# The first modulation weights as f32 halves converted on the chip, the second x load later, and new engine orders in a two-layer recurrence backbone

## The edit

The four modulation weights of layer 0 are loaded as eight f32 halves, into the space of hT, ogT and the later x buffers, and seven halves are converted to bf16 by VectorE and one (5) by ScalarE. The load of x of quarter 0 moves behind the first projection weight, and its squares, roots and norms move from the fixed start into the lists. GpSimd waits for the conversions before it issues x of quarter 1. Some small tables are computed later in the start. The matmuls of one output bank run own products first, then the state terms, with one start flag for the bank. The lists of all four engines are new; only their first lines are shown.

```diff
 ORDER = {
     "PE": """
-        h04 h06 h05 h03 h01 h02 h07 h00 h24 h25 h21 h26 h22 h20 h27 b00 h23 a00 a02 v04 g020 b02 v05 g000 q00 v00 h12 h14 h13 h15 h16 h17 h11 h10 g100 a10 q01
...
+        h24 h26 h20 h22 h21 h25 h23 h27 a02 h01 b02 h03 h05 h02 h04 v04 h07 q02 h06 h00 g020 b12 h13 b00 a00 g100 h15 S0210 h12 h16 h14 v05 h11 h17 g000 T021
+        h10 a12 q00 a01 m10 T020 b01 K021 v02 g110 a11 q01 a10 S0200 b10 K020 q10 q12 S0000 T000 g010 b11 O020 S0100 T010 m11 v01 T011 v03 v00 K011 T001 v12
...
     "ACT": """
-        h06 h04 h02 h00 h24 h20 h22 b00 h26 a00 L001 L000 s5 s7 s6 v04 s4 v05 e1 a02 b02 g000 q00 g020 v00 h12 h14 h16 h10 g100 X000 L020 L021 X001 b01 a01
...
+        h20 h26 h24 s0 s1 s3 s2 h22 e0 s4 s6 s5 s7 e1 a02 b02 L021 h02 h04 v04 h00 h06 L020 X021 q02 g020 a00 b12 b00 g100 X020 h16 h12 L000 L121 h14 v05 L001
+        A02 h10 g000 T021 a01 a12 q00 b01 X000 v02 L010 T020 L120 L011 X001 X010 q01 g110 a10 a11 L110 X011 L100 b10 q12 T000 q10 b11 g010 O020 T010 L111 X120
...
     "DVE": """
-        h05 h01 h03 h07 h21 h27 h25 h23 X000 c5 c6 c4 c7 X001 h17 h13 h11 h15 M000 X020 M001 S0000 X011 M011 X021 X010 S0010 X101 M020 X100 X111 M010 M021
...
+        h25 h27 h21 h23 c1 c0 c2 c3 h01 h03 h05 c7 c5 c6 c4 X021 h07 h13 X020 M021 S0210 h15 M020 h17 h11 X001 X000 K021 X121 m10 M000 X010 X011 M010 K020
...
+        ogT_rows = ogT[:, :, :].rearrange("p k t -> p (k t)").bitcast(F32)
+        ada_f = [hT_rows[:, 2048 * i:2048 * (i + 1)] for i in range(3)] + [ogT_rows[:, 2048 * i:2048 * (i + 1)] for i in range(3)] + \
+            [at(86112 + 8192 * i, 2048) for i in range(2)]
...
-        first_blocks = [4 * q + j for q in QORD[:2] for j in range(4)]
+        first_blocks = [4 * q + j for q in QORD[:1] for j in range(4)]
...
                 for cg in range(4):
-                    pe.wait_ge(*ld_m0[cg].end())
+                    pe.wait_ge(*d_ca.at({0: 1, 1: 3, 2: 4, 3: 7}[cg]))
+                    if cg == 2:
+                        pe.wait_ge(*a_ca.at(5))
                     columns(O[cg // 2][:, (cg % 2) * 24:(cg % 2) * 24 + 24], ada0[cg]).then_inc(*p_m0.up(cg))
...
+                sums = []
...
-                    turn = own + terms if j % 2 == 0 else terms + own
-                    for t, (st, r) in enumerate(turn):
-                        mm = eng.matmul(out, lhsT=st, rhs=r, start=t == 0, stop=t == len(turn) - 1)
+                    sums.append((out, own, terms))
+                for out, own, terms in sums:
+                    for t, (st, r) in enumerate(own):
+                        mm = eng.matmul(out, lhsT=st, rhs=r, start=t == 0 and out is sums[0][0], stop=False)
+                for out, own, terms in sums:
+                    for t, (st, r) in enumerate(terms):
+                        mm = eng.matmul(out, lhsT=st, rhs=r, start=False, stop=t == len(terms) - 1 and out is sums[3][0])
                 mm.then_inc(*p_o0.up(e))
...
+            def ada_half(i):
+                act.wait_ge(*ld_m0[i].end())
+                eng.copy(out=flat(ada0[i // 2])[:, 2048 * (i % 2):2048 * (i % 2 + 1)], in_=ada_f[i]).then_inc(*a_ca.up(i))
+
+            def tables():
...
-                for q in QORD[:2]:
+                act.wait_ge(*d_set.at("cst"))
...
             setup()
             norm0()
+            ada_half(5)
+            tables()
...
+            def ada_half(i):
+                dve.wait_ge(*ld_m0[i].end())
+                eng.tensor_scalar(out=flat(ada0[i // 2])[:, 2048 * (i % 2):2048 * (i % 2 + 1)], in0=ada_f[i], scalar1=1.0, scalar2=None,
+                                  op0=ALU.mult).then_inc(*d_ca.up(i))
...
             setup()
-            retention_tables()
+            for i in range(4):
+                ada_half(i)
             for b in first_blocks:
                 normed_x(b)
+            for i in (4, 6, 7):
+                ada_half(i)
+            bounds()
+            retention_tables()
             adaln0()
+            retention_flags()
             handlers = {"c": normed0, "h": modulate0, "X": scans0, "M": decayed0, "K": chain0, "S": mask0, "O": gated0, "J": gated_out, "Y": residual, "N": normed1, "H": modulate1}
             for e in plan["DVE"]:
...
             def load_m0(cg):
-                eng.dma_start(out=flat(ada0[cg]), in_=ada_w_d[0, cg]).then_inc(*ld_m0[cg].up("a"))
+                for hf in range(2):
+                    eng.dma_start(out=ada_f[2 * cg + hf], in_=ada_w_d[0, cg, :, 2048 * hf:2048 * (hf + 1)]).then_inc(*ld_m0[2 * cg + hf].up("a"))
...
             load_x(QORD[0])
-            load_x(QORD[1])
             for cg in range(4):
                 load_m0(cg)
             load_h0(0)
+            load_x(QORD[1])
             load_v0(0)
+            setup()
+            pool.wait_ge(*d_ca.end())
             load_x(QORD[2])
             load_h0(1)
             load_v0(1)
             eng.dma_start(out=flat(Wl), in_=w_low_d).then_inc(*ld_l.up("l"))
-            setup()
             handlers = {"E": ends0, "C": keys0, "A": gains0, "B": flagged0, "K": states0, "R": scaled0}
             for e in plan["POOL"]:
```

More of the change, by code:

```diff
@@ L103 @@
     "PE": """
-        h04 h06 h05 h03 h01 h02 h07 h00 h24 h25 h21 h26 h22 h20 h27 b00 h23 a00 a02 v04 g020 b02 v05 g000 q00 v00 h12 h14 h13 h15 h16 h17 h11 h10 g100 a10 q01
-        b01 a01 v03 S0000 b10 T001 v01 b11 q02 v02 S0010 l42 T000 l41 T011 S0110 m10 g010 q10 K000 a12 b12 a11 K011 T010 S0100 T020 K001 v13 v10 K010 K020 q12
-        g110 O000 q11 S0210 S0200 T021 l40 O010 g120 b21 K021 T100 R010 a21 K100 v14 T111 O020 m11 T110 a20 S1100 S1110 v15 R000 S1000 q22 K110 b20 a22 b22
-        K111 T101 g200 q21 S1210 K101 S1010 T120 S1200 m12 q20 O110 b31 T121 v12 K120 K121 T211 v11 O100 S2110 g210 g220 S2100 a30 T210 a31 T201 R110 T200
@@ new lines @@
+        h10 a12 q00 a01 m10 T020 b01 K021 v02 g110 a11 q01 a10 S0200 b10 K020 q10 q12 S0000 T000 g010 b11 O020 S0100 T010 m11 v01 T011 v03 v00 K011 T001 v12
+        K000 R020 S0010 S1200 K001 K010 a22 S0110 T120 g120 q11 O000 a20 O010 v10 S1000 T100 T111 v11 S1110 R010 b22 b21 K100 b20 K120 m12 T110 a21 T101 q21
+        K111 S1010 g210 g220 T121 K110 S1100 R000 v15 K101 b31 q20 O110 v13 q22 S1210 O100 q31 K121 T211 a31 S2110 a32 O120 T210 a30 S2000 T200 v14 K211 m13
+        v24 K200 S2100 R120 K210 R110 R100 g200 g310 b30 T220 g300 b32 S2200 K220 T221 v20 S2210 g320 K221 T201 q32 K201 O210 S2010 q30 l42 O220 O200 v25
@@ new lines @@
+        S3200 T311 T320 y42 R210 g400 S3110 g420 S3210 T321 k41 K311 l41 z42 K320 K321 l40 q41 q42 S3000 z41 y40 T300 S3010 R220 z40 T310 S3100 k42 T301 g410
+        K300 k40 v23 K301 y52 y41 K310 O320 v21 q40 R200 z52 T420 g421 v30 O300 v34 O310 k52 v33 R320 q52 S4210 S4201 S4200 g401 T421 v22 S4000 S4211 K420
+        g411 T401 S4001 T400 T411 K421 y50 v35 S4011 K411 v31 R300 T410 K401 R310 S4110 z51 q51 K400 S4101 z50 k51 y51 S4100 O420 O421 S4111 S4010 g520 g521
+        v32 S5211 T521 K410 R420 S5200 O400 q50 R400 T520 k50 O410 O411 m04 S5201 R410 O401 R421 S5210 g511 g510 K521 T511 K520 S5001 S5010 T501 S5110 R401
@@ L116 @@
+        g501 g500 T500 K511 S5111 K501 R411 m05 O520 S5000 O521 n11 R521 K500 n01 R520 n10 T510 S5011 S5101 n00 S5100 K510 O501 O500 J80 J81 J91 R500 R501 J90
+        Ja1 Ja0 O510 Jb0 Jb1 O511 J00 J01 J11 R510 H21 J10 J21 J20 R511 H25 H26 J30 H23 H20 J31 J41 J40 J51 H22 J50 J61 H03 J60 J70 J71 H04 H00 H01 H07 H06
+        H27 H02 H24 H13 H17 H15 H14 H16 H11 H10 H05 H12
     """,
     "ACT": """
-        h06 h04 h02 h00 h24 h20 h22 b00 h26 a00 L001 L000 s5 s7 s6 v04 s4 v05 e1 a02 b02 g000 q00 g020 v00 h12 h14 h16 h10 g100 X000 L020 L021 X001 b01 a01
@@ L119 @@
[L119 to L126, removed]
@@ L127 @@
-        O501 R500 R501 Ya Y9 O510 Yb O511 R510 n01 Y0 R511 Y1 Y2 H22 Y3 Y4 Y5 H20 H04 Y6 H26 H00 Y7 H24 H02 H06 H14 H10 H16 H12
+        h20 h26 h24 s0 s1 s3 s2 h22 e0 s4 s6 s5 s7 e1 a02 b02 L021 h02 h04 v04 h00 h06 L020 X021 q02 g020 a00 b12 b00 g100 X020 h16 h12 L000 L121 h14 v05 L001
+        A02 h10 g000 T021 a01 a12 q00 b01 X000 v02 L010 T020 L120 L011 X001 X010 q01 g110 a10 a11 L110 X011 L100 b10 q12 T000 q10 b11 g010 O020 T010 L111 X120
+        v03 T011 A00 v01 L101 v00 T001 R020 v12 X100 X111 a22 q11 O000 T120 a20 g120 X110 O010 v10 T100 L220 L200 X101 A10 v11 T111 A12 X121 R010 b20 b22 b21
@@ new lines @@
+        L201 L211 T110 q21 T101 a21 g210 g220 R000 T121 L210 X211 L221 O110 v15 X210 v13 q20 q22 O100 b31 q31 L311 A20 X200 X220 T211 a31 T210 O120 a32 a30
+        T200 X221 v14 L320 v24 L300 L310 R120 R110 X201 R100 T220 A22 g310 g200 b32 g300 b30 L321 T221 L301 v20 T201 X311 g320 O210 q32 q30 X320 l42 O220 O200
+        X321 X310 T311 v25 R210 y42 T320 A30 g400 T321 g420 A32 k41 X300 X301 z42 l40 L420 q41 l41 L421 q42 y40 z41 z40 T300 L401 T310 R220 X420 T301 k42 g410
+        L400 k40 v23 y41 L411 y52 O320 X421 q40 v21 R200 L410 g421 A42 O300 T420 z52 X400 v30 O310 v33 v34 R320 X401 L521 k52 q52 T421 X410 X411 g401 v22 T401
@@ L128 @@
```

(55 more changed lines are left out.)

## The computation

```python
for l in range(DEPTH):                      # DEPTH = 2, D_MODEL = 1024
    sh, sc, g = split(silu(cond) @ ada_w[l] + ada_b[l], 3)
    h = rms_norm(x, norm_w[l]) * (1.0 + sc) + sh
    if l % 2 == 0:                          # layer 0
        p = h @ w_in                        # 1024 x 4128
        # HGRN2 (4 heads) | GLA (4 heads): chunked scans forward and backward
        out = (group_rms_norm(o) * silu(gates)) @ w_out
    else:                                   # layer 1: retention, 8 heads
        out = odd_mixer(h, ...)
    x = x + g * out
y = rms_norm(x, final_norm_w)
```

## Where the time went without the edit

| | |
|---|---|
| median of 3 | 686.96 us |
| the profiled execution's own time | 683.67 us |
| its span on the slowest core | 682.1 us |
| PE busy | 601.9 us (88%) |
| ScalarE busy | 475.1 us (70%) |
| VectorE busy | 444.6 us (65%) |
| GpSimd busy | 246.2 us (36%) |
| first modulated chunk on ScalarE | 49.50 us |
| first projection matmul | 54.19 us |

### Profiler output for the unedited kernel

How to read it: one execution, slowest core, us unless ns; L and a number is a source line. 1 busy time by engine, 2 the same in 40 slices (tenths; PEclk the granted TensorE clock), 3 DMA queues, 4 the chain that set the end, 5 groups by cost and what they waited for, 6 DMA issues and landing times.

```text
span 682.1 us, 14136 instructions; the slowest of 8 cores (676.4 to 682.1 us)
## 1 busy us (share of the span) xinstructions
PE 601.9 (88%) x4528; PEld 357.4 (52%) x4528; DVE 444.6 (65%) x777; ACT 475.1 (70%) x839; POOL 246.2 (36%) x302
## 2 busy tenths in 40 slices
PE   0029999989999999999997699999999999998895
PEld 0026566647665765544543456665656656455442
DVE  0304667679889888976785842655647566566876
ACT  2608998989999987764652814767667685667685
POOL 6000318537375655325410003042331423404374
PEclk9999999999999999997998799999999999998998
DMA  8999508740653323527789394221517226235544
GB/s 233 192 169 227 101 1 127 114 94 15 126 104 86 56 63 52 100 48 201 211 252 228 111 151 78 56 48 55 113 36 147 47 55 109 57 100 166 190 168 180
DMA packets 41796, 79.56 MB, mean 117 GB/s; under 512 B 3534, under 2 KB 28778, under 8 KB 38908
## 3 DMA queue, kind: packets, MB, share of 16 engines
q0 software_dynamic: 7408, 40.16, 32.7%
q1 hardware_dynamic: 34316, 38.50, 18.1%
HBM read 90.47 MB, written 22.04 MB: 165 GB/s over the span
## 4 chain that ended last, share of the span: by engine, by line
PE 71%; DMA 10%; DVE 8%; issue 5%; ACT 5%; POOL 1%; DVEq 0%; ACTq 0%; SPq 0%; POOLq 0%
PE P L622 20%; DMA mem<-ada_w 6%; PE P L799 6%; PE S L622 5%; PE O L622 4%; PE P L753 4%; DMA mem<-x 3%; PE Y L622 2%; PE Y L753 2%; PE O L638 2%; PE X L622 2%; PE O L893 2%; PE X L753 2%; PE Y L859 2%; PE S L871 2%
## 5 line engine op out<-in xcount | busy, mean ns | idle before, releaser
L622 PE MATMUL P<-hT,mem 128*128 128x512 bf16 x688 | 162.2, 383 | 3.4 <-ACT mem L1209 2.0
L622 PEld LDWEIGHTS P<-hT,mem 128*128 128x128 bf16 x688 | 66.1, 99 | 77.9 <-issue 10.0
L1910 POOL TENSOR_TENSOR mem<-mem 128x512 bf16<-128x512 f32 x24 | 27.7, 1156 | 138.6 <-ACT mem L1248 132.2
L1807 POOL TENSOR_TENSOR xe<-mem,zero 128x8 f32<-128x8 f32 x36 | 11.8, 334 | 110.0 <-DVE mem L1468 109.7
L1630 DVE TENSOR_TENSOR mem<-P,mem 128x512 bf16<-128x512 f32 x32 | 21.9, 683 | 40.9 <-PE P L622 40.9
L1468 DVE TENSOR_TENSOR_SCAN mem<-consts_sb,mem 128x516 f32<-128x516 f32 x36 | 46.0, 1276 | 3.7
L799 PE MATMUL P<-mem,hT 128*128 128x256 bf16 x384 | 45.3, 273 | 0.2 <-DVE mem L1633 0.2
L799 PEld LDWEIGHTS P<-mem,hT 128*128 128x128 bf16 x384 | 37.5, 98 | 5.3 <-issue 0.5
L1880 POOL TENSOR_TENSOR ogT<-ogT,mem 128x512 bf16<-128x512 bf16 x24 | 30.6, 1282 | 26.4 <-ACT mem L1159 26.2
L1652 DVE TENSOR_TENSOR mem<-S,mem 128x512 bf16<-128x512 f32 x48 | 32.7, 684 | 11.3 <-PE S L871 11.2
L1005 ACT ACTIVATE mem<-mem 128x1024 bf16<-128x1024 f32 x17 | 17.9, 1054 | 30.7 <-DVE mem L1562 29.0
(11 more groups left out here) (394 smaller groups left out, 1531.4 us busy)
## 6 DMA issues: line engine op xcount, KB each, us to landing
mem<-ada_w POOLq DMA_DIRECT2D x12, 1024.0 KB, 13.0
y<-mem SPq DMA_DIRECT2D x14, 512.0 KB, 6.2
mem<-x POOLq DMA_DIRECT2D x3, 2048.0 KB, 18.9
mem<-w_h POOLq DMA_DIRECT2D x6, 1024.0 KB, 10.2
mem<-x SPq DMA_DIRECT2D x12, 512.0 KB, 5.9
mem<-w_h POOLq DMA_DIRECT2D x8, 768.0 KB, 8.7
mem<-w_v POOLq DMA_DIRECT2D x8, 512.0 KB, 8.9
mem<-w_o POOLq DMA_DIRECT2D x4, 1024.0 KB, 12.0
```

What stands on the lines that cost most here:

```text
L622: mm = eng.matmul(bank[:, :], lhsT=W[:, kc, c0:c0 + 128], rhs=hT[:, kc, tok0:tok0 + 512], start=kc == 0, stop=kc == 7)
L1910: eng.tensor_tensor(out=rs1, in0=r1[n % 2], in1=gates(h)[:, p * 512:(p + 1) * 512], op=ALU.mult).then_inc(*g_w.up((h, p)))
```

## On the chip

New time over old: 1.0122, so slower.

The changed kernel takes 693.9 us (median of 4, 692.68 to 695.62) against 685.86 us before (median of 4, the three of the table and one more): 1.0122 times, 95% interval 1.0085 to 1.0158. It is 8.0 us slower. Its cores also lie further apart than before: 679.7 to 694.1 us in the profiled execution, where they lay within 676.4 to 682.1.

What follows compares the result with a forecast made beforehand. It took the start as bound by one in-order load queue, and by TensorE from the first projection on. 686.96 + 9.4 lost - 2 given back = 694.4 us, 8 times in 10 between 685 and 701.

Steps and rivals of the forecast that it cites:

- f32 loads make nothing shorter: Layer 0 modulation weights: cast loads already read 344 GB/s, f32 loads moved 305; only the order moves, modulation about 5 us sooner.
- x of quarter 0 lands at 54 us, h22 waits for its squares, the first projection starts at 59 instead of 54.2 us: Kernel start: late x and ScalarE's four squares, 1.06 us each, ahead of h22 delay the first projection to about 59 us.
- The bank of a02, the first projection group, is free at 69.3 us: ScalarE's list squares the x landing at 63.8 us before evicting a02, so its bank is free only at about 69.3 us.
- 9.4 us of projection work lost: TensorE until that bank is free: five projection groups of 1.73 us and three transposes fewer done than before, 9.4 us.
- 2 us given back: TensorE idles only 7 us between 130 and 250 us; the new order was credited with recovering 2 of them.

## Looking back

### Why the prediction had the time, and where its reasons fell short

The change made the kernel 8.0 us slower (693.9 against 685.86 us), and the forecast was 694.4 us. The main cause is the set of new engine lists. Put alone into the kernel before, with its cast loads and its early x, they took 694.45 us, 1.0126 times before; all the rest of the change, without the lists and with x in its old place, took 685.08 us, 0.9979 times. The forecast had named the lists, but together with the late x, and that half of the reason is wrong. That the sum came out within 0.5 us is in part luck: two of its terms were off, in opposite directions.

- **"f32 loads make nothing shorter."** Right to within 0.3 us a weight: the f32 stretches read 311 to 336 GB/s, the cast ones 344, the four weights are used 6.3 us apart where it was 6.6, and conversion of the last half takes 1.23 us. Modulation starts 4.6 us sooner (44.88 against 49.50), where 5 were forecast, because one x load less lies ahead of it.
- **"x of quarter 0 lands at 54 us, h22 waits for its squares, the first projection starts at 59 instead of 54.2 us."** (h22 is a chunk of quarter 2 that ScalarE modulates and every projection of that quarter needs.) All of it is in the trace: x at 53.4 us, h22 at 57.54 us, the projection at 58.69 us. As a cause it falls: with x early and the lists alone, the first projection started between 53.95 and 57.66 us, and the kernel was as slow.
- **"The bank of a02, the first projection group, is free at 69.3 us."** Its eviction began at 70.99 us and TensorE went on at 71.73; I had left out a table load of 1.28 us and counted x of quarter 1 a microsecond early.
- **"9.4 us of projection work lost."** About right in size: between 50 and 100 us TensorE is busy 38.1 us on the mean of the eight cores and 48.5 before, so some 10 us less. Some of what is left runs at the lower clock, which the forecast did not count: over the whole span the slowest core keeps TensorE busy 609.2 us for the matmuls that took 601.9 before, at a mean granted clock of 0.963 instead of 0.977. With the lists alone it is 610.1 us, so this too comes with the lists.
- **"2 us given back."** This term was too small, and a second cost was missing, and the two errors nearly cancelled. Layer 1 started 2.7 us later than before (mean of four cores, 391.6 against 388.9 us), so some 7 us had come back by then on those. On the other four, the slowest core among them, it started 9.1 us later. What sets these apart is a wait that the forecast did not have: the new GpSimd list issues weight loads at 200.7, 204.4, 211.5 and 213.8 us, around two 64 KB loads of scan states at 210 us. These took 18.1 us to land on core 3 and 5.2 us on core 0. With two of the weight loads moved behind them they landed in 2.0 to 3.2 us on every core, and the kernel took 690.31 us, 3.6 us less. The time is that of the slowest core, so a wait that strikes only some cores is paid all the same: the slowest gained, while the mean span of the eight hardly moved (686.2 and 686.0 us over four executions each).

The Trainium skill, DMA: Bandwidth & Descriptors, Queues, rings and completion order, says that each DMA engine takes turns between its queues packet by packet; from that one would expect a small load beside large ones to land early. The trace bears this out on four cores (5.2 to 6.3 us) and not on the other four (16.9 to 18.6 us), and the measurement decides. What held the load on those four was not isolated.

**What stays open.** With that wait gone, 0.6% remain over before (690.31 us), and they belong to the lists too: the lists alone without the wait took 1.0103 times before (1.007 to 1.0135), and with it 1.0126. The intervals of those two overlap, so what the wait costs is shown in the changed kernel only. The obvious reading is the idle TensorE around 60 to 72 us: with the lists alone ScalarE stood idle for 10.55 us, the last 5.6 of them with a finished group waiting, since its list had the squares of a later x first. Three rearrangements filled this gap and none was faster. With the evictions first but the squares 6 us late the changed kernel took 700.82 us. With the lists alone, that wait gone and the squares nearly in time it took 1.0144 of before. With eleven projection groups ahead of all steps that need late loads TensorE ran without a gap from 60 to 80 us on the slowest core, and idled between 80 and 91 us instead; 1.0102, the same as without the edit (1.0103). So filling one gap moved it to the next wait. The place is known better than the cause: between 100 and 300 us TensorE is busy 191 to 196 us on every core of all these kernels and 191 to 194 before, so the busy time that is missing is that of 50 to 100 us (41.6 to 43.0 us in the last rearrangement, 47.7 to 49.1 before). Which steps set the pace there, the scans, exponentials or state steps of the first pair, was not isolated. Nor was the late x of quarter 0 run with the lists of before.

### What to carry to other kernels

A new order that comes with new loads is a change of its own: run it alone, with the old loads, before crediting or blaming the loads. A gap of one engine in fixed lists is not yet a cost: fill it in a run, and look where the next one opens. And look at each core: a small load that others wait for is better issued ahead of bulk loads, since the time is that of the slowest core, and in each of the three traces with this GpSimd list four or five of the eight cores met the long wait.

### What the runs showed of the hardware

TensorE's granted clock fell after waits that the kernel before doesn't have. On core 3 of the changed kernel a projection group at 72.11 us, behind a wait of 4.50 us, took 3.62 us for its 8 matmuls. Groups of this kind took 1.89 us before: 1.2 GHz instead of 2.4. Two stretches around it, and under them 50 to 60 us on core 1, where the first group of 8 took 3.57 us after a wait of 12.06 us:

```profile
70.00:80.00 10.00, 8.27 (x38) 4.12 (x39) 4.88 (x7) 9.27 (x14) 2.27 (x4) 0.67 0.72 122
...
71.50:75.50 4.00, 3.77 (x12) 1.59 (x13) 2.00 (x4) 3.86 (x6) 0.53 (x1) 0.50 0.29 55
...
50.00:60.00 10.00, 1.51 (x4) 0.58 (x5) 1.36 (x3) 5.32 (x11) 0.00 (x0) 0.50 1.01 273
```

Each of these groups took 1.7 us more for it. On core 3 the first group, at 58.69 us, took 3.57 us as well, though the record of the granted clock gives 1.00 for that stretch there, so the durations are the surer sign. The Trainium skill, TensorE: Matmul & The Clock Gate, Part 1, names two states of the array's clock, 1.2 GHz when idle and 2.4 GHz when busy; the trace agrees (3.62 us at a granted clock of 0.50, 1.89 us at 1.00).

The same 64 KB load, beside the same weight loads, landed in 5.2 to 6.6 us on some cores and in 16.9 to 19.1 us on others, with only one case of 8.6 us between them in the three kernels with this GpSimd list that were looked at core by core. Which cores were struck changed from kernel to kernel (1, 3, 5, 7 in the changed one; 0, 3, 5, 7 with the lists alone).
